# Early loads, two embeddings multiplied ahead and a gather order of its own at the entry of a decoder layer's last stage

## The chip, the core and the metric

The kernel runs on one core of one Trainium2 chip. The metric is device microseconds (us) of one execution; a time is given as the median of three timed runs. The trace comes from one further execution under the hardware profiler. TensorE is PE in the rows (PEld is its weight load), VectorE is DVE, ScalarE is ACT, GpSimd is POOL and SyncE is SP; a "q" behind a name (SPq, POOLq) marks the engine's sequencer, which issues DMAs.

## The reference, cut to what matters

One layer of a hybrid decoder over 2048 prompt rows and 8 sample rows, model width 1024. The mixer and the 32 experts come first; the change is in what follows them:

```python
def trunk_layer(x, p, ...):
    mix, new_state = parallel_mixer(rmsnorm(x, g_mix), ...)
    h = x + mix
    h = h + hier_moe(rmsnorm(h, g_ffn), ...)          # top-2 of 8 experts in one of 4 groups
    h = h + sigmoid(h @ w_pg) * rmsnorm(p @ w_ple_l, ple_g)
    return h, new_state
y_prompt = rmsnorm(hp, final_norm_g)
```

Here `p` has 256 columns, `w_ple` is 256x1024 and `w_pg` (in the kernel `w_ple_gate`) is 1024x1024. All is float32.

## The kernel before, in words

The program has four stages with a barrier of all engines between them: projections and the recurrent head, the chunk head with routing, the experts, and a last stage. A float32 product with large weights is made of three matmuls in a faster type: each weight matrix is split into a high and a low part (ACT copies the high part, DVE subtracts it for the low part), and so is the activation. The split weights lie in four slots `w_hi`/`w_lo`; slots 0 and 1 live through the whole program, slots 2 and 3 until the last stage.

**Experts (L1850 to L2120).** SP streams each expert's three matrices into `raw[0..2]`, one half at a time, each half as soon as DVE has split the last content (`lo_ready`). POOL gathers the token rows of a block into `rows_in`; PE transposes and multiplies; ACT stores the result to `y_dram` (L2052). Behind the last expert SP loads the two halves of `w_ple_gate` into `raw[0]` and `raw[1]` (L1957), which ACT and DVE split as if they were a further expert's. The stage ends when ACT has seen its last store land (L2077).

**Last stage (L2126 to L2342).** 17 tiles of 128 rows (the last has 8), worked off by `tiles(tile)` on each engine: a hardware loop over pairs of tiles and three tiles written out behind it. For tile t, with b its parity:

- SP loads `h_in[b]` (512 KB) and `p_in[b]` (128 KB); POOL gathers the two experts' rows `y1[b]`, `y2[b]` from `y_dram` (two indirect DMAs at L2213, 512 KB each).
- DVE's `combine(t)` (L2306, L2308) makes `h2` out of them, in two instructions, and counts `h2_ready`.
- PE's `transposes(t)` (L2244, and L2246 for p) wait for `h2_ready`; ACT's and DVE's `hT_half` copy the results out as a high and a low part (L2276 for p, L2278, L2314).
- PE's `tile(t)`: the embedding p @ `w_ple` (L2254, 8 matmuls in plain float32 into banks `L`), the gate's first half (L2261, 24 matmuls into `G[0]`), `transposes(t + 1)`, and the gate's second half (24 matmuls into `G[1]`).
- ACT squares the embedding for its norm (L2284, L2285) and takes the tanh of each gate half (L2288); DVE multiplies (`em1` at L2321, L2326), adds (L2328), does `combine(t + 2)`, and then, when POOL has the norm's factor, scales the output (L2335), which SP stores.

So the order on PE per tile is embedding, gate half, transposes of the next tile, gate half. `combine(t + 2)` stands on DVE behind tile t's last sum and ahead of tile t's output.

At the stage's entry SP issues seven loads in one go: tile 0's h and p, `w_ple` (1 MB), the two gain vectors `pleg_b` and `fing_b` broadcast to all partitions (512 KB each), tile 1's h and p (L2198 to L2203). POOL issues the four gathers of tiles 0 and 1 one behind the other (L2235, L2236).

Of the kernel before, what the change touches and what calls it, by code (L numbers as in the profile page):

```python
# [20 lines left out]
P = 128  # L21
# [57 lines left out]
def program(nc, a, o):  # L79
    with ExitStack() as whole:  # L80
# [37 lines left out]
        w_lo = [keep(f"w_lo{s}", [P, PART], F32R) for s in range(2)]  # L118

# [13 lines left out]
        with ExitStack() as body:  # L133
# [3 lines left out]
            with ExitStack() as mix_scope:  # L137
# [113 lines left out]
                with ExitStack() as one_scope:  # L251
# [3 lines left out]
                    raw_all = s1("raw_all", [P, RING * PIECE])  # L255
# [799 lines left out]
                with ExitStack() as two_scope:  # L1055
                    def s2(name, shape, dt=F32):
# [15 lines left out]
                    hn = s2("hn", [P, D])  # L1072
                    hnT = s2("hnT", [P, KD, P])
# [9 lines left out]
                    dec = s2("dec", [P, 32 + 6 * VI + 5 * P + 3 * CPIECE])  # L1083
# [10 lines left out]
                              dec[:, 32 + 6 * VI + 5 * P:32 + 6 * VI + 5 * P + D]]  # L1094
# [756 lines left out]
            lo_ready = sem("lo_ready")  # L1851
            with ExitStack() as expert_scope:
# [273 lines left out]
        with ExitStack() as late:  # L2126
            def sb(name, shape, dt=F32):
# [5 lines left out]
            p_in = [sb(f"p_in{b}", [P, PLE]) for b in range(2)]  # L2133
            yi = [sb(f"yi{b}", [P, 2], I32) for b in range(2)]

            w_ple = sb("w_ple", [P, KP, D])
            pleg_b = sb("pleg_b", [P, D])
            fing_b = sb("fing_b", [P, D])
            late_loaded = sem("late_loaded")
# [17 lines left out]
            (yi_ready, h2_part, h2_ready, tp3, hT_hi_ready, hT_lo_ready, pT_ready, ple_mm, gate_mm, ple_sq, gate_tanh,  # L2157
             ple_rstd, em1, em2, h3_ready, h3_sq, h3_rstd, out_ready, out_stored, pl_steps, p3_steps) = [sem(n) for n in (
                "yi_ready h2_part h2_ready tp3 hT_hi_ready hT_lo_ready pT_ready ple_mm gate_mm ple_sq gate_tanh "
# [7 lines left out]
            def tiles(tile):  # L2167

                def loop(eng):
                    with eng.Fori(0, NT // 2 - 1) as pair:  # L2170
                        for b in range(2):
                            tile(pair * 2 + b, pair, b, P, P, P)
                    tile(NT - 2, NT // 2 - 1, 0, P, P, NS)
                    tile(NT - 1, NT // 2 - 1, 1, P, NS, 0)
                    tile(NT, NT // 2, 0, NS, 0, 0)
                return loop

            with nc.Block() as block:  # L2178
                p_rows = a["p_prompt"][0].rearrange("b s d -> (b s) d")
# [3 lines left out]
                def _(sp_):  # L2183
                    def load(t, b, r):
                        sp_.dma_start(h_in[b][0:r, :], h_dram[bass.ds(t * P, r), :]).then_inc(hp_sem[b], 16)
                        src = p_rows[bass.ds(t * P, P), :] if r == P else a["p_sample"][0].rearrange("b s d -> (b s) d")
                        sp_.dma_start(p_in[b][0:r, :], src).then_inc(hp_sem[b], 16)

                    def tile(t, turn, b, r, r1, r2):
                        if r2:  # L2190
                            sp_.wait_ge(h2_ready, t + 1)
                            sp_.wait_ge(tp3, t + 1)
# [15 lines left out]
                def _(pool):  # L2208
# [26 lines left out]
                    gather(0, 0, P)  # L2235
                    gather(1, 1, P)  # L2236
# [3 lines left out]
                def _(pe):  # L2240
                    def transposes(t, b, r):
                        pe.wait_ge(h2_ready, t + 1)
                        for k in range(KD):
                            pe.transpose(T[k // 4][:, (k % 4) * P:(k % 4) * P + r], h2[b][0:r, k * P:(k + 1) * P], ident[0:r, 0:r])  # L2244
                        for k in range(KP):
                            ins = pe.transpose(PT[:, k * P:k * P + r], p_in[b][0:r, k * P:(k + 1) * P], ident[0:r, 0:r])  # L2246
                        ins.then_inc(tp3, 1)

                    def tile(t, turn, b, r, r1, r2):
                        pe.wait_ge(pT_ready, t + 1)  # L2250
                        for n in range(2):
                            pe.wait_ge(em1, 2 * t + 1 + n)
                            for k in range(KP):
                                ins = pe.matmul(L[n][0:r, :], pT[b][:, k, 0:r], half(w_ple[:, k, :], n), start=(k == 0), stop=(k == KP - 1))  # L2254
                        ins.then_inc(ple_mm, 1)
                        pe.wait_ge(hT_lo_ready, 2 * t + 2)
# [15 lines left out]
                def _(act):  # L2272
                    def hT_half(t, b, r):
                        quarter = lambda bank: bank[:, :].rearrange("p (k n) -> p k n", k=4)[:, :, 0:r]
                        act.wait_ge(tp3, t + 1)
                        act.activation(pT[b][:, :, 0:r], quarter(PT)[:, 0:KP, :], ACT.Copy).then_inc(pT_ready, 1)  # L2276
# [3 lines left out]
                    def tile(t, turn, b, r, r1, r2):  # L2280
# [3 lines left out]
                        act.activation(half(junk3, 0, r), L[0][0:r, :], ACT.Square, accum_out=st3[0:r, 0:1]).then_inc(ple_sq, 1)  # L2284
                        act.activation(half(junk3, 1, r), L[1][0:r, :], ACT.Square, accum_out=st3[0:r, 1:2]).then_inc(ple_sq, 1)  # L2285
# [8 lines left out]

                    hT_half(0, 0, P)
# [3 lines left out]
                def _(dve):  # L2299
                    STT = dve.scalar_tensor_tensor  # L2300

                    def combine(t, turn, b, r):
                        dve.wait_ge(hp_sem[b], 32 * turn + 32)
# [13 lines left out]
                    def tile(t, turn, b, r, r1, r2):  # L2317

                        for n in range(2):
                            dve.wait_ge(gate_tanh, 2 * t + n + 1)  # L2320
                            STT(half(emb, n, r), half(tg, n, r), 1.0, L[n][0:r, :], ALU.add, ALU.mult).then_inc(em1, 1)  # L2321
# [19 lines left out]
                    dve.wait_ge(late_loaded, 48)  # L2341
# [29 lines left out]
```

## Time and profile before

| | |
|---|---|
| time, median of three runs (lowest to highest) | 2317.01 us (2316.78 to 2321.98) |
| profiled execution, own time | 2317.24 us |
| its span in the trace | 2315.6 us (1.64 us lie around it) |
| PE busy | 2183.1 us, 94% of the span |
| DVE busy | 1486.7 us, 64% |
| ACT busy | 973.8 us, 42% |
| last stage, from SP's first load (2022.06) to the end | 293.5 us |

The trace is read from the end back: the chain of waits says what released each step of the last stage, the timeline of one engine says when its instructions began and what the idle time before them ended with, and the table by stretches gives TensorE's granted clock (1.00 is the upper of its two levels, 2.4 GHz, and 0.50 the lower, 1.2 GHz) and the bytes moved.

### The profile page before, as it was taken

The page shows a single profiled execution, that of the slowest core. Times are in us where ns is not written, and L with a number is a line of the kernel's source. Part 1 is how long each engine was busy: PE and PEld are TensorE (multiplying, and loading weights), DVE is VectorE, ACT ScalarE, POOL GpSimd, SP SyncE. Part 2 cuts the span into 40 slices and gives each one's busy share as a digit, 9 for nine tenths or more (in the row PEclk, how much of TensorE's full clock was granted, in tenths as well). Part 3 has the DMA queues.
Part 4 walks back from the last instruction along what each step waited for, and adds up shares of the span by engine and source line. Part 5 has one row for each costly group of instructions (what it writes and reads, how often), then busy time and mean ns, then how long its engine had stood idle before and what let it go on. Part 6 is the DMA issues. An engine that isn't in the chain of part 4 may idle for free. (4 is left out here: it accounts for less than half of the span.)

```text
span 2315.6 us, 33758 instructions
## 1 busy us (share of the span) xinstructions
PE 2183.1 (94%) x10675; PEld 1797.2 (78%) x10676; DVE 1486.7 (64%) x2860; ACT 973.8 (42%) x1567; POOL 413.0 (18%) x571
## 2 busy tenths in 40 slices
PE   6999999999899999993889999999999999879998
PEld 5888888887688888882778888888888888657775
DVE  4787778777556666555545466686666676845564
ACT  4433343334332222221535355565555565623332
POOL 1121101010234332432000000000000000023332
PEclk9999999999899999996999999999999999989999
DMA  6101111122634333222795668797776777844431
GB/s 225 58 36 64 63 47 48 63 96 68 189 104 135 123 138 114 101 78 99 282 373 194 243 229 323 259 397 277 272 272 240 293 287 301 300 147 154 153 129 56
DMA packets 160328, 407.09 MB, mean 176 GB/s; under 512 B 18835, under 2 KB 22347, under 8 KB 160014
## 3 DMA queue, kind: packets, MB, share of 16 engines
q1 hardware_dynamic: 138518, 337.17, 40.5%
q0 software_dynamic: 14560, 43.11, 5.6%
q10 hardware_dynamic: 7200, 26.22, 2.8%
q8 instruction: 22, 0.36, 0.1%
q14 instruction: 28, 0.23, 0.0%
HBM read 330.12 MB, written 84.82 MB: 179 GB/s over the span
## 5 line engine op out<-in xcount | busy, mean ns | idle before, releaser
L2095 DVE TENSOR_TENSOR w_lo<-raw,w_hi 128x2048 fp32r<-128x2048 f32 x196 | 434.9, 2286 | 49.6 <-ACT w_hi L2031 49.6
L2031 ACT ACTIVATE w_hi<-raw 128x2048 fp32r<-128x2048 f32 x196 | 358.6, 1929 | 27.5 <-DMA raw<-in_w 27.5
L224 PE MATMUL bank<-w_hi,mix_x 128*128 128x512 f32 x816 | 337.2, 413 | 6.9 <-DVE w_lo L207 3.1
L226 PE MATMUL bank<-w_hi,mix_x 128*128 128x512 f32 x816 | 327.7, 402 | 0.0
L225 PE MATMUL bank<-w_lo,mix_x 128*128 128x512 f32 x816 | 326.2, 400 | 0.0
L1996 PE MATMUL bank<-w_hi,x_hi 128*128 128x512 f32 x784 | 305.9, 390 | 2.1 <-DVE x_lo L2087 2.1
L1998 PE MATMUL bank<-w_hi,x_lo 128*128 128x512 f32 x784 | 305.9, 390 | 0.0
L1997 PE MATMUL bank<-w_lo,x_hi 128*128 128x512 f32 x784 | 305.7, 390 | 0.0
L224 PEld LDWEIGHTS bank<-w_hi,mix_x 128*128 128x128 f32 x816 | 159.3, 195 | 40.3 <-issue 3.9
L226 PEld LDWEIGHTS bank<-w_hi,mix_x 128*128 128x128 f32 x816 | 157.9, 193 | 35.3
L225 PEld LDWEIGHTS bank<-w_lo,mix_x 128*128 128x128 f32 x816 | 159.3, 195 | 31.0
L1996 PEld LDWEIGHTS bank<-w_hi,x_hi 128*128 128x128 f32 x784 | 147.7, 188 | 33.2 <-issue 2.5
L1998 PEld LDWEIGHTS bank<-w_hi,x_lo 128*128 128x128 f32 x784 | 147.6, 188 | 30.7
L1997 PEld LDWEIGHTS bank<-w_lo,x_hi 128*128 128x128 f32 x784 | 147.6, 188 | 30.6
L2014 PE MATMUL bank<-w_hi,hidT_hi 128*128 128x512 f32 x392 | 157.6, 402 | 12.5 <-ACT hidT_hi L2031 12.4
L2015 PE MATMUL bank<-w_lo,hidT_hi 128*128 128x512 f32 x392 | 153.7, 392 | 0.0
L2100 DVE SCALAR_TENSOR_TENSOR up<-tanh_h,bank 128x512 f32<-128x512 f32 x49 | 33.4, 683 | 168.0 <-ACT tanh_h L2057 168.0
L1969 POOL DMA_INDIRECT rows_in<-hn_dram,entry x50 | 50.3, 1005 | 450.8 <-PE bank L1987 410.8
L2031 ACT ACTIVATE hidT_hi<-bank 128x256 fp32r<-128x256 f32 x98 | 34.2, 383 | 218.1 <-PE bank L2004 218.1
L2261 PE MATMUL bank<-w_hi,hT_hi 128*128 128x512 f32 x272 | 113.8, 419 | 0.0
L839 DVE SCALAR_TENSOR_TENSOR qkT<-qkin,cwt,qkT 128x128 f32<-128x128 f32 x384 | 111.5, 353 | 3.4
L238 POOL TENSOR_SCALAR stat<-stat 128x4 f32<-128x4 f32 (+3 forms) x67 | 14.4, 215 | 538.1 <-ACT junk L697 286.4
(306 smaller groups left out, 3987.5 us busy)
## 6 DMA issues: line engine op xcount, KB each, us to landing
raw<-in_w SPq DMA_DIRECT2D x192, 1024.0 KB, 9.3
y_dram<-y_sb ACTq DMA_DIRECT2D x50, 512.0 KB
xT_dram<-mix_x SPq DMA_DIRECT2D x34, 512.0 KB, 3.5
mix_x<-xT_dram SPq DMA_DIRECT2D x34, 512.0 KB, 4.5
raw_all<-in_w_in SPq DMA_DIRECT2D x24, 512.0 KB, 5.7
small<-in_x_prompt SPq DMA_DIRECT2D x16, 512.0 KB
xr_sb<-in_x_prompt SPq DMA_DIRECT2D x16, 512.0 KB
h_dram<-h_sb SPq DMA_DIRECT2D x16, 512.0 KB
```

The lines of the kernel that those rows point to most:

```text
L224: pe.matmul(bank[:, :], x_hi[:, k, :], wh[:, k, :], start=(k == 0), stop=False)
L225: pe.matmul(bank[:, :], x_hi[:, k, :], wl[:, k, :], start=False, stop=False)
L226: ins = pe.matmul(bank[:, :], x_lo[:, k, :], wh[:, k, :], start=False, stop=(k == KD - 1))
L839: st.do(STT(cv[:, k, :], src, cwt[:, k, j:j + 1], cv[:, k, :], ALU.mult, ALU.add))
L1996: pe.matmul(bank[:, :], x_hi[:, k, :], wh[:, k, :], start=(k == 0), stop=False)
L1997: pe.matmul(bank[:, :], x_hi[:, k, :], wl[:, k, :], start=False, stop=False)
L1998: ins = pe.matmul(bank[:, :], x_lo[:, k, :], wh[:, k, :], start=False, stop=(k == KD - 1))
L2014: pe.matmul(Y[n][:, :], hidT_hi[:, k, :], wh[:, k, cols], start=(k == 0), stop=False)
L2015: pe.matmul(Y[n][:, :], hidT_hi[:, k, :], wl[:, k, cols], start=False, stop=False)
L2031: return act.activation(out, in_, ACT.Copy)
L2095: dve.tensor_tensor(w_lo[slot(j, m)][:, cols], raw[m][:, cols], w_hi[slot(j, m)][:, cols].bitcast(F32), ALU.subtract).then_inc(lo_ready, 1)
L2261: ins = pe.matmul(G[n][:, :], x[b][:, k, :], w[n][:, k, :], start=(k == 0 and p == 0), stop=(k == KD - 1 and p == 2))
```

## The change

A buffer `shared` of 20 KB per partition is allocated at the start and held throughout. It takes the place of `raw_all` in the first stage, of `hn`, `hnT` and `dec` in the second, of `raw[2]` and `rows_in` in the experts' stage, and of `w_ple`, `pleg_b`, `p_in` and `fing_b` in the last. All that is allocated behind it lies at other addresses than before.

- SP loads `w_ple`, `pleg_b` and the p rows of tiles 0 and 1 in the experts' block, behind the halves of `w_ple_gate`, once DVE has split the last expert's third matrix. `fing_b` lies where `rows_in` was and is loaded at the last stage's entry.
- At that entry SP loads tile 0's h, waits for tile 0's two gathers, then loads tile 1's h and `fing_b`. POOL waits likewise before it issues tile 1's gathers.
- PE transposes p for tiles 0 and 1 and multiplies both embeddings before `transposes(0)`; tile 1's goes into the gate's banks `G`, from which ACT copies it to a new tile `pre`. ACT and DVE read tile 1's embedding from `pre`. PE's `tile(0)` and `tile(1)` hold no embedding any more, and `tile(0)` waits for the copies.
- The p rows get their own semaphores (`pp_sem`, `ptp`) and their transposes stand behind those of h, from tile 2 on.
- Tiles 0 and 1 are written out ahead of the loop on every engine.

```diff
+        shared = keep("shared", [P, RING * PIECE])
...
-                    raw_all = s1("raw_all", [P, RING * PIECE])
+                    raw_all = shared
...
-                    hn = s2("hn", [P, D])
-                    hnT = s2("hnT", [P, KD, P])
+                    hn = shared[:, 4 * D:5 * D]
+                    hnT = shared[:, 3 * D:4 * D].rearrange("p (k n) -> p k n", k=KD)
...
-                raw = [eb(f"raw{m}", [P, PART]) for m in range(PARTS)]
+                raw = [eb(f"raw{m}", [P, PART]) for m in range(PARTS - 1)] + [shared[:, 0:PART]]
...
-                rows_in = eb("rows_in", [P, D])
+                rows_in = shared[:, PART:PART + D]
...
+                        sp_.wait_ge(lo_ready, 2 * parts_before(NE - 1, 2) + 2)
+                        sp_.dma_start(w_ple, a["w_ple"][0].rearrange("(k p) n -> p k n", p=P)).then_inc(late_loaded, 16)
+                        sp_.dma_start(pleg_b, a["ple_norm_g"][0, :].partition_broadcast(P)).then_inc(late_loaded, 16)
+                        for b in range(2):
+                            sp_.dma_start(p_in[b], p_rows[b * P:(b + 1) * P, :]).then_inc(pp_sem[b], 16)
                         sp_.wait_ge(spare_filled, (MAXBLK + 1) * 16)
...
-                    with eng.Fori(0, NT // 2 - 1) as pair:
+                    for b in range(2):
+                        tile(b, 0, b, P, P, P)
+                    with eng.Fori(1, NT // 2 - 1) as pair:
...
-                    load(0, 0, P)
-                    for dst, src in ((w_ple[:, :, :], a["w_ple"][0].rearrange("(k p) n -> p k n", p=P)),
-                                     (pleg_b[:, :], a["ple_norm_g"][0, :].partition_broadcast(P)),
-                                     (fing_b[:, :], a["final_norm_g"].partition_broadcast(P))):
-                        sp_.dma_start(dst, src).then_inc(late_loaded, 16)
-                    load(1, 1, P)
+                    load_h(0, 0, P)
+                    sp_.wait_ge(yg_sem[0], 32)
+                    load_h(1, 1, P)
+                    sp_.dma_start(fing_b, a["final_norm_g"].partition_broadcast(P)).then_inc(gain_loaded, 16)
...
                     gather(0, 0, P)
+                    hold(pool, yg_sem[0], 32)
                     gather(1, 1, P)
...
+                        if not isinstance(t, int) or t > 1:
+                            embed(t, b, r, L)
                         pe.wait_ge(hT_lo_ready, 2 * t + 2)
                         pe.wait_ge(lo_ready, 2 * PG_PARTS)
+                        if isinstance(t, int) and t == 0:
+                            pe.wait_ge(pre_ready, 2)
                         for n in range(2):
+                            if early(t):
+                                pe.wait_ge(gate_tanh, n + 1)
...
+                                if not isinstance(t, int) or t > 0:
+                                    p_transposes(t + 1, turn + b, 1 - b, r1)
...
+                    for b in range(2):
+                        p_transposes(b, 0, b, P, (PT, PS[7])[b])
+                    pe.wait_ge(late_loaded, 32)
+                    embed(0, 0, P, L)
+                    embed(1, 1, P, G)
                     transposes(0, 0, P)
-                    pe.wait_ge(late_loaded, 48)
                     tiles(tile)(pe)
...
+                    for b in range(2):
+                        pT_copy(b, b, P, (PT, PS[7])[b])
+                    act.wait_ge(ple_mm, 2)
+                    for n in range(2):
+                        act.activation(half(pre, n), G[n][:, :], ACT.Copy).then_inc(pre_ready, 1)
                     hT_half(0, 0, P)
```

## Rows read from the trace of the kernel before

**Rows 1.** Chain that ended last, from 2024 us: start us, us, engine, output, line, count
```profile
2024.38 11.15 DMA y<-y_dram,yi
2035.65 1.30 DVE hs L2306
...
2038.31 1.97 PE bank L2244 x8
2040.28 0.44 PE bank L2246 x2
...
2041.27 6.31 PE bank L2254 x8
2047.58 5.50 PE bank L2261 x24
2053.08 0.87 PE bank L2244 x8
...
2054.17 5.47 PE bank L2261 x24
2059.64 3.43 PE bank L2254 x8
...
2075.09 3.43 PE bank L2254 x8
```

**Rows 2.** Timeline of SP's queue at the entry: start us, us of the issue, what
```profile
2022.06 0.34 SPq L2185 DMA_DIRECT2D h_in<-h_dram  x1
...
2022.92 0.43 SPq L2202 DMA_DIRECT2D w_ple<-in_w_ple  x1
```

**Rows 3.** Gathers y: landing of all 34, of those issued 2024.38, then 2040.78
```profile
DMA to landing us min/median/max: 4.3/7.3/12.1
...
DMA to landing us min/median/max: 11.2/11.2/11.2
...
DMA to landing us min/median/max: 6.1/6.1/6.1
```

**Rows 4.** DMA issues on the page: count, KB each, median us to landing
```profile
w_ple<-in_w_ple SPq DMA_DIRECT2D x1, 1024.0 KB, 8.8
```

**Rows 5.** Stretches: us, busy PE PEld DVE ACT POOL, granted clock, DMA share, GB/s
```profile
2022.00:2024.00 2.00, 0.00 (x0) 0.00 (x0) 0.00 (x0) 0.00 (x0) 1.07 (x2) 0.67 0.48 145
...
2032.00:2034.00 2.00, 0.00 (x0) 0.00 (x0) 0.00 (x0) 0.00 (x0) 0.00 (x0) 0.50 1.01 406
...
2046.00:2048.00 2.00, 2.00 (x6) 0.91 (x6) 0.00 (x0) 0.39 (x1) 0.00 (x0) 0.86 0.10 34
```

**Rows 6.** Timeline of DVE at the last expert and in tile 0
```profile
1997.15 13.30 DVE L2095 TENSOR_TENSOR w_lo<-raw,w_hi 128x2048 fp32r<-128x2048 f32 x6 [1.00 <-ACT w_hi L2031]
...
2065.35 1.28 DVE L2308 SCALAR_TENSOR_TENSOR hs<-y,wtok,hs 128x1024 f32<-128x1024 f32 x1 [0.15 <-DVE hs L2306]
```

**Rows 7.** Timeline of ACT and DVE behind tile 0's transposes
```profile
2041.02 1.08 ACT L2278 ACTIVATE hT_hi<-bank 128x512 fp32r<-128x512 f32 x2
...
2041.65 1.29 DVE L2314 TENSOR_TENSOR hT_lo<-bank,hT_hi 128x512 fp32r<-128x512 f32 x2 [3.39 <-ACT hT_hi L2278]
```

**Rows 8.** Timeline of PE in an earlier stage, behind an idle gap
```profile
619.51 1.76 PE L231 MATMUL bank<-ident,mix 128*128 128x128 f32 x8 [2.38 <-DVE mix L1505]
```

**Rows 9.** Stretches around that gap, columns as in Rows 5
```profile
618.00:620.00 2.00, 0.49 (x3) 0.49 (x4) 1.97 (x4) 0.56 (x1) 0.36 (x1) 0.95 0.44 135
...
626.00:628.00 2.00, 2.00 (x9) 1.61 (x8) 0.94 (x1) 1.03 (x1) 0.99 (x1) 0.85 0.96 193
```

**Rows 10.** Timeline of POOL: tile 2's gathers behind the first h2
```profile
2038.51 0.18 POOL L2210 COPY yi<-yrow 128x2 int32 x1 [9.98 <-DVE hs L2308]
...
2040.78 0.93 POOL L2213 DMA_INDIRECT y<-y_dram,yi  x1 [0.30 <-issue]
```

**Rows 11.** Timeline at an earlier stage's entry: SP's and PE's first instruction
```profile
600.63 0.33 SPq L1173 DMA_DIRECT2D mix<-ha_dram  x1
...
600.67 1.09 PE L1367 MATMUL bank<-ident,th 128*128 128x128 f32 x4 [3.50 <-PEq L1053]
```

**Rows 12.** One line of the experts: duration ns min/median/max, first and last start
```profile
L1996 PE MATMUL bank<-w_hi,x_hi x784: 389/389/791, 1107.3 to 2009.9; 128*128 128x512 f32 x196
```

More of the change, by code:

```diff
@@ L1082, in program @@
                     CPIECE = VC * P
-                    dec = s2("dec", [P, 32 + 6 * VI + 5 * P + 3 * CPIECE])
+                    dec = shared[:, 0:32 + 6 * VI + 5 * P + 3 * CPIECE]
                     G = lambda c, w=1: dec[:, c:c + w]
@@ L1093, in program @@
                     by_way = [hn[:, :], hnT[:, :, :].rearrange("p k n -> p (k n)"), h_sb[:, :], xr_sb[:, :],
-                              dec[:, 32 + 6 * VI + 5 * P:32 + 6 * VI + 5 * P + D]]
+                              shared[:, D:2 * D]]
                     o_raw = [sem(f"o_raw{i}") for i in range(len(by_way))]
@@ L1851, in program @@
             lo_ready = sem("lo_ready")
+            late_loaded = sem("late_loaded")
+            pp_sem = [sem(f"pp_loaded{b}") for b in range(2)]
+            w_ple = shared[:, 0:KP * D].rearrange("p (k n) -> p k n", k=KP)
+            pleg_b = shared[:, 2 * D:3 * D]
+            p_in = [shared[:, 3 * D + b * PLE:3 * D + (b + 1) * PLE] for b in range(2)]
+            fing_b = shared[:, 4 * D:5 * D]
+            p_rows = a["p_prompt"][0].rearrange("b s d -> (b s) d")
             with ExitStack() as expert_scope:
@@ L2132, in program @@
             y2 = [sb(f"y2_{b}", [P, D]) for b in range(2)]
-            p_in = [sb(f"p_in{b}", [P, PLE]) for b in range(2)]
+            pre = sb("pre", [P, D])
             yi = [sb(f"yi{b}", [P, 2], I32) for b in range(2)]
[L2136 to L2139, printed above, removed]
+            gain_loaded = sem("gain_loaded")
             PG_PARTS = NE * PARTS + 2
@@ L2176, in tiles, with early @@
                 return loop
+            def early(t):
+                return isinstance(t, int) and t == 1
             with nc.Block() as block:
-                p_rows = a["p_prompt"][0].rearrange("b s d -> (b s) d")
                 y_out = o["y_p"].rearrange("b s d -> (b s) d")
@@ L2183, in _, with load_h @@
                 def _(sp_):
+                    def load_h(t, b, r):
+                        sp_.dma_start(h_in[b][0:r, :], h_dram[bass.ds(t * P, r), :]).then_inc(hp_sem[b], 16)
                     def load(t, b, r):
-                        sp_.dma_start(h_in[b][0:r, :], h_dram[bass.ds(t * P, r), :]).then_inc(hp_sem[b], 16)
+                        load_h(t, b, r)
                         src = p_rows[bass.ds(t * P, P), :] if r == P else a["p_sample"][0].rearrange("b s d -> (b s) d")
-                        sp_.dma_start(p_in[b][0:r, :], src).then_inc(hp_sem[b], 16)
+                        sp_.dma_start(p_in[b][0:r, :], src).then_inc(pp_sem[b], 16)
                     def tile(t, turn, b, r, r1, r2):
@@ L2191, in tile @@
                             sp_.wait_ge(h2_ready, t + 1)
-                            sp_.wait_ge(tp3, t + 1)
+                            sp_.wait_ge(ptp, t + 1)
                             load(t + 2, b, r2)
@@ L2240, in _, with p_transposes @@
                 def _(pe):
+                    def p_transposes(t, turn, b, r, bank=PT):
+                        pe.wait_ge(pp_sem[b], 16 * turn + 16)
+                        for k in range(KP):
+                            ins = pe.transpose(bank[:, k * P:k * P + r], p_in[b][0:r, k * P:(k + 1) * P], ident[0:r, 0:r])
+                        ins.then_inc(ptp, 1)
                     def transposes(t, b, r):
@@ L2243, in transposes, with embed, tile @@
                         for k in range(KD):
-                            pe.transpose(T[k // 4][:, (k % 4) * P:(k % 4) * P + r], h2[b][0:r, k * P:(k + 1) * P], ident[0:r, 0:r])
-                        for k in range(KP):
-                            ins = pe.transpose(PT[:, k * P:k * P + r], p_in[b][0:r, k * P:(k + 1) * P], ident[0:r, 0:r])
+                            ins = pe.transpose(T[k // 4][:, (k % 4) * P:(k % 4) * P + r], h2[b][0:r, k * P:(k + 1) * P], ident[0:r, 0:r])
                         ins.then_inc(tp3, 1)
-                    def tile(t, turn, b, r, r1, r2):
+                    def embed(t, b, r, banks):
                         pe.wait_ge(pT_ready, t + 1)
                         for n in range(2):
-                            pe.wait_ge(em1, 2 * t + 1 + n)
+                            if not early(t):
+                                pe.wait_ge(em1, 2 * t + 1 + n)
                             for k in range(KP):
-                                ins = pe.matmul(L[n][0:r, :], pT[b][:, k, 0:r], half(w_ple[:, k, :], n), start=(k == 0), stop=(k == KP - 1))
+                                ins = pe.matmul(banks[n][0:r, :], pT[b][:, k, 0:r], half(w_ple[:, k, :], n), start=(k == 0), stop=(k == KP - 1))
                         ins.then_inc(ple_mm, 1)
+                    def tile(t, turn, b, r, r1, r2):
+                        if not isinstance(t, int) or t > 1:
+                            embed(t, b, r, L)
                         pe.wait_ge(hT_lo_ready, 2 * t + 2)
                         pe.wait_ge(lo_ready, 2 * PG_PARTS)
+                        if isinstance(t, int) and t == 0:
+                            pe.wait_ge(pre_ready, 2)
                         for n in range(2):
+                            if early(t):
+                                pe.wait_ge(gate_tanh, n + 1)
                             for k in range(KD):
@@ L2272, in _, with pT_copy @@
                 def _(act):
+                    def pT_copy(t, b, r, bank=PT):
+                        act.wait_ge(ptp, t + 1)
+                        src = bank[:, 0:PLE].rearrange("p (k n) -> p k n", k=KP)
+                        act.activation(pT[b][:, :, 0:r], src[:, :, 0:r], ACT.Copy).then_inc(pT_ready, 1)
                     def hT_half(t, b, r):
                         quarter = lambda bank: bank[:, :].rearrange("p (k n) -> p k n", k=4)[:, :, 0:r]
+                        if not isinstance(t, int) or t > 1:
+                            pT_copy(t, b, r)
                         act.wait_ge(tp3, t + 1)
-                        act.activation(pT[b][:, :, 0:r], quarter(PT)[:, 0:KP, :], ACT.Copy).then_inc(pT_ready, 1)
                         for n in range(2):
@@ L2283, in tile @@
                             act.wait_ge(h3_sq, t)
-                        act.activation(half(junk3, 0, r), L[0][0:r, :], ACT.Square, accum_out=st3[0:r, 0:1]).then_inc(ple_sq, 1)
-                        act.activation(half(junk3, 1, r), L[1][0:r, :], ACT.Square, accum_out=st3[0:r, 1:2]).then_inc(ple_sq, 1)
+                        for n in range(2):
+                            if early(t):
+                                act.wait_ge(pre_ready, n + 1)
+                            act.activation(half(junk3, n, r), half(pre, n) if early(t) else L[n][0:r, :], ACT.Square,
+                                           accum_out=st3[0:r, n:n + 1]).then_inc(ple_sq, 1)
                         for n in range(2):
@@ L2293, in tile @@
                         act.activation(junk3[0:r, :], h3[0:r, :], ACT.Square, accum_out=st3[0:r, 4:5]).then_inc(h3_sq, 1)
+                    for b in range(2):
+                        pT_copy(b, b, P, (PT, PS[7])[b])
+                    act.wait_ge(ple_mm, 2)
+                    for n in range(2):
+                        act.activation(half(pre, n), G[n][:, :], ACT.Copy).then_inc(pre_ready, 1)
                     hT_half(0, 0, P)
@@ L2302, in combine @@
                     def combine(t, turn, b, r):
-                        dve.wait_ge(hp_sem[b], 32 * turn + 32)
+                        dve.wait_ge(hp_sem[b], 16 * turn + 16)
                         dve.wait_ge(yg_sem[b], 32 * turn + 32)
@@ L2320, in tile @@
                             dve.wait_ge(gate_tanh, 2 * t + n + 1)
-                            STT(half(emb, n, r), half(tg, n, r), 1.0, L[n][0:r, :], ALU.add, ALU.mult).then_inc(em1, 1)
+                            STT(half(emb, n, r), half(tg, n, r), 1.0, half(pre, n) if early(t) else L[n][0:r, :], ALU.add, ALU.mult).then_inc(em1, 1)
                             if n == 0 and r1:
@@ L2340, in _ @@
                     combine(1, 0, 1, P)
-                    dve.wait_ge(late_loaded, 48)
+                    dve.wait_ge(late_loaded, 32)
+                    dve.wait_ge(gain_loaded, 16)
                     tiles(tile)(dve)
```

4 lines of the change are left out of this document (2 added, 2 removed).

## Prediction

> **What bounds the kernel now.** I read the chain of waits first, from its end back. The reader is to see that in the last stage it runs through PE without a break, 15.45 us per tile: 5.47 + 0.87 + 0.22 + 5.47 + 3.43; only the entry holds something else. There tile 0's second gather takes 11.15 us, two DVE instructions follow, then cold transposes, and tile 0's embedding takes 6.31 us where the later ones take 3.43 [rows 1]. So the change can gain at the entry and in tiles 0 and 1, not in the fifteen tiles behind, whose work on PE stays the same.
>
> Next the issues and landings say why the gather is slow. From 2022.06 on SP has seven loads in flight, some 3.3 MB, beside 2 MB of POOL's four gathers [rows 2]; tile 0's second gather lands after 11.2 us, while of all 34 the quickest took 4.3, and one issued at 2040.78, beside one pair of h and p loads, 6.1 [rows 3]. The DMA engines were full (share 1.01, 406 GB/s) in that stretch [rows 5]. Last, the granted clock: it fell from the upper to the lower level within 2022 to 2024 (mean 0.67) and was back at the upper one at 2046.6, since 0.86 over 2 us is 0.56 us low and 1.44 high [rows 5]. That is 5.3 us after the first embedding matmul at 2041.27 [rows 1].
>
> **The change part by part.** All sums are against the profiled execution's own 2317.24 us (span 2315.6 and 1.64 around it), 0.23 above the median.
>
> **Early loads.** SP issues `w_ple`, `pleg_b` and p behind the halves of `w_ple_gate`, when DVE has done four of the six subtractions that began at 1997.15, thus at about 2006 [rows 6]. They are 1.8 MB; at 406 GB/s [rows 5] they need 4.5 us, and `w_ple` itself took 8.8 us at the entry's worst [rows 4], so they are in by 2015, 7 us before they are needed. On SP's queue only the final wait of the block stands behind them. I cost them at nothing; without that cover the embeddings would start 9 us later.
>
> **Gather order.** Ahead of tile 0's gathers only tile 0's h is left, 512 KB instead of 3.3 MB. For the second gather's landing the bounds are 4.3 and 6.1 us [rows 3]; I take 5.0, as little runs beside it: it lands at 2029.4 instead of 2035.5. From landing to the first transpose the trace shows 2.8 us (2035.53 to 2038.31) [rows 1], so `h2` of tile 0 is ready at 2032.2.
>
> **Embeddings ahead.** PE now has work at once. p's two transposes took 0.44 us and another 0.55 passed until the first embedding matmul [rows 1]; from 2022.1 that gives 2023.2. Sixteen matmuls follow: 6.31 / 8 = 0.79 us each at the low clock, 3.43 / 8 = 0.43 at the high one [rows 1]. All low they end at 2035.8, all high at 2030.1. With the clock rising 5.3 us after the first, as before, 6.7 are done by 2028.5, and the other 9.3 take 4.0: end at 2032.5. That is just behind `h2`, so the embeddings, not the gathers, release the transposes; a gather earlier than 5.0 us gains nothing more.
>
> **From there to the gate.** Transposes 0.87 at the high clock [rows 1], to 2033.4. On ACT, two copies to `pre` stand ahead of the two `hT_hi` copies; each pair is 1.08 us [rows 7], so ACT is done at 2034.8, and DVE's last half ends 0.8 later as before (2042.94 against 2042.10) [rows 7]: the gate starts at 2035.6. Both pairs were covered by the embedding before and are now on the path. Gate half, transposes, gate half are 5.5 + 0.87 + 5.47, with 0.3 for the pipeline's end: done at 2047.7 at the high clock.
>
> **The clock in that gap.** PE idles about 2.2 us between transposes and gate. In an earlier stage an idle time of 2.38 us ahead of 619.51 [rows 8] made the clock fall (0.95 in 618 to 620), and it rose again only at 626.6 [rows 9]. Such a fall at the gate's start costs, for 3.4 to 6.7 us at the low level, where a matmul takes 0.79 / 0.43 = 1.84 times as long, 46% of that: 1.6 to 3.1 us; no fall costs 0. I take 1.6, the middle: tile 0's gate ends at 2049.3. Before, it ended at 2059.64 [rows 1]. **Gain at tile 0: 10.3 us.**
>
> **Tile 1** has no embedding, which takes out 3.43. But what is late next? `transposes(2)`, in the middle of tile 1, need `combine(2)`, which DVE ended at 2066.63 [rows 6], 7.0 us after tile 0's gate (2059.64). PE used to reach them after 3.43 + 5.47 = 8.9 us; now it does after 5.47. It waits 1.5 us. **Gain: 1.9 us.** From tile 2 on the embedding is back, and with it the slack of 1.9 us; p's transposes only change places with those of h.
>
> **The new waits.** POOL's wait for tile 0's gathers holds back tile 1's: copy and issue start 0.3 us behind the landing, and the second gather is issued 2.3 us later [rows 10], at 2032.0. SP's wait likewise holds back tile 1's h and `fing_b`. Beside tile 1's gathers run h of tile 1, `fing_b` and, from `h2` on, h and p of tile 2: more than beside the 6.1 us row, less than beside the 12.1 [rows 3]. With 7 us they land at 2039.0; `combine(1)` (2.8) is done at 2041.8, and PE asks for it after the first gate half at 2041.1, or 2042.7 with the clock low. I cost it at nothing; with 12.1 us it would be 4 us.
>
> **Moved memory.** The stages ahead have the same instructions; the matmuls of the experts that read slots 0 and 1 and those that read 2 and 3 show one duration, 389 ns as least and median [rows 12]. I take nothing.
>
> Sum: 10.3 + 1.9 = 12.2 us; 2317.24 - 12.2 = 2305.0, and by the median 2304.8.
>
> **Rivals.**
>
> *The clock stays up* through the gap: another 1.6 us, 2303.2. For it, the gap before 2035.6 is bordered by dense matmuls; against it, [rows 8, 9].
>
> *Tile 1's gathers come late*: with 12.1 us from issue, PE's first gate half is followed by 4 us of waiting: 2308.8. For it, both of tile 1's gathers took about that before; against it, 5.4 MB were in flight then and some 3 now.
>
> *The embeddings are slower*: the clock rises only behind them, so they end at 2035.8: 3.3 us, 2308.1. Against it, the clock rose in the midst of eight such matmuls [rows 1, 5]. Or PE starts late. At the stage's entry PE is now the first to be needed, and its first instructions must be at hand. At an earlier entry PE's first instruction came 0.04 us behind SP's [rows 11], which speaks against a delay; the nearest price is the quickest gather's landing, 4.3 us [rows 3]: at most 2309.1. The Trainium skill ("Runtime: NRT & Kernel Launch", section "Instruction fetch mechanics") states that a taken branch to a target outside the fetched window forces a DMA fetch of the page first; by that rule this entry would pay such a fetch. No row here shows one at an entry where PE has work at once.
>
> *The loads aren't early in fact*, as when SP's wait passes late: the embeddings begin with `w_ple` at 2031.7 as before, all the rest 8 us later: 2313. Against it, DVE's row at 1997 to 2010 [rows 6].
>
> *Slower than before: moved memory.* Slots 2 and 3 and most tiles lie 20 KB further. If matmuls on moved slots ran slower by 7 ns each, half of the experts' 3528 matmuls (49 blocks of 72) would lose 12.2 us and cancel the gain; at twice that the kernel takes 2317 us and more. Against it, equal durations for the slots now [rows 12], which differ in place already.
>
> **How the numbers follow.** The forecast, with the clock falling or half falling, 0.55 at 2304.8; the clock stays up 0.18 (2303.2 or a little less); late gathers 0.12 (2308.8); slow embeddings or a late PE 0.09 (2308.1 to 2309.1); loads not early 0.03 (2313); moved memory 0.03. The range takes in the first four: its lower end is the forecast without the fall (1.6), with the embeddings hidden behind the earliest `h2` (0.9), and without the wait in tile 1 (1.3 of its 1.5): 2301.0; its upper end the late gathers or late PE, 2309.1. A measurement of this kernel can tell about 0.3%, 7 us, from no change. Faster by that means under 2310.1: 0.93. Within: 0.05. Slower: 0.02.
>
> **What would show it.** Tile 0's second gather lands 4.3 to 6.1 us after its issue; 16 embedding matmuls begin near 2023.2 and end near 2032.5, before the first `transposes`; the gate's first matmul near 2035.6; a stretch at the low clock behind it; a PE wait of about 1.5 us ahead of the transposes within tile 1, put down to DVE's L2308; 15.45 us per tile from tile 2 on; the experts' matmuls still at 389 ns. The prediction is wrong if PE waits long within tile 0 (tile 1's gathers), if the embeddings start late, or if the stages ahead take another time than now.

## The result and the profile after

The changed kernel takes 2302.93 us (median of four runs, 2301.72 to 2305.2) beside 2317.56 for the kernel before in the same comparison: a ratio of 0.9939, 95% interval 0.9927 to 0.9951, thus 14.1 us (11.4 to 16.9) less. Forecast were 12.2 us and 2304.8 us, in a range of 2301.0 to 2309.1.

The profiled execution took 2305.2 us, its span 2303.6. Since the moment at which the last stage begins differs by several us from execution to execution, I compare that stage by itself, from SP's first load in it to the end of the span: 2303.6 - 2022.29 = 281.3 us, against 293.5 before. That is 12.2 us.

The chain of waits after, start us, us, engine, output, line, count, answers to [rows 1]:

```profile
2024.61 5.42 DMA y<-y_dram,yi
...
2030.14 1.30 DVE hs L2358
...
2031.46 1.29 DVE hs L2360
...
2032.81 1.11 PE bank L2269 x8
...
2033.93 0.60 ACT hT_hi L2322
...
2034.56 1.30 DVE hT_lo L2366 x2
...
2035.91 7.35 PE bank L2293 x24
2043.25 0.87 PE bank L2269 x8
2044.13 5.47 PE bank L2293 x24
...
2054.87 1.29 DVE hs L2360
...
2056.21 1.09 PE bank L2269 x8
2057.31 0.22 PE bank L2263 x2
2057.52 5.48 PE bank L2293 x24
2063.00 3.43 PE bank L2278 x8
```

Tile 0's gather is down from 11.15 to 5.42 us, no embedding (L2278) stands in front of tile 0's gate (L2293) or tile 1's, and tile 1's gate is through at 2063.00 instead of 2075.09. Two things have come in: the gate's first half takes 7.35 us instead of 5.5, and the chain leaves PE once, through DVE's `combine` at 2054.87. PE's own timeline shows why; the brackets are the idle time before and its releaser:

```profile
2022.33 0.63 PE L2263 MATMUL bank<-ident,shared 128*128 128x128 f32 x4 [3.84 <-PEq L1935]
2023.26 8.65 PE L2278 MATMUL bank<-shared,hz 128*128 128x512 f32 x16 [0.30 <-issue]
2032.81 1.09 PE L2269 MATMUL bank<-ident,hs 128*128 128x128 f32 x8 [0.90 <-DVE hs L2360]
2035.91 0.50 PE L2293 MATMUL bank<-w_hi,hT_hi 128*128 128x512 f32 x1 [2.01 <-DVE hT_lo L2366]
...
2056.21 1.09 PE L2269 MATMUL bank<-ident,hs 128*128 128x128 f32 x8 [1.19 <-DVE hs L2360]
```

The sixteen embedding matmuls (records of the trace) fill PE from 2023.26 to 2031.91. PE then waits 0.90 us for tile 0's `h2`, 2.01 for the copies, and in tile 1 1.19 for tile 2's `h2`. The stretches (busy PE, PEld, DVE, ACT, POOL, granted clock, DMA share, GB/s) answer to [rows 5]:

```profile
2026.00:2028.00 2.00, 2.00 (x6) 0.97 (x5) 0.00 (x0) 0.00 (x0) 0.00 (x0) 0.90 0.91 344
...
2034.00:2036.00 2.00, 0.09 (x1) 0.10 (x1) 1.29 (x2) 2.00 (x6) 1.19 (x3) 1.00 0.94 349
2036.00:2038.00 2.00, 2.00 (x6) 1.57 (x7) 0.00 (x0) 0.17 (x2) 1.70 (x2) 0.66 1.01 366
2038.00:2040.00 2.00, 2.00 (x6) 1.56 (x5) 0.00 (x0) 0.00 (x0) 1.25 (x5) 0.50 1.00 391
2040.00:2042.00 2.00, 2.00 (x10) 1.64 (x10) 1.76 (x2) 0.00 (x0) 0.00 (x0) 0.99 0.66 268
```

The clock rose at 2026.4 (0.90 over 2 us is 0.4 us low), in the midst of the embeddings, and fell again at 2036.6, 0.7 us behind the idle time ahead of the gate, until 2040.0: some 3.4 us.

### The profile page after: what moved, and what is told of

Its sections match the earlier page's. It is cut to its first block and busy times, and to the rows that moved or that the text cites. A ratio compares the mean times of both kernels' runs of the same rounds, so it can differ in the third digit from the quotient of the medians.

```text
span 2303.6 us, 33708 instructions
## 1 busy us (share of the span) xinstructions
PE 2183.3 (95%) x10675; PEld 1797.0 (78%) x10676; DVE 1487.3 (65%) x2860; ACT 974.8 (42%) x1569; POOL 416.4 (18%) x571
## 5 line engine op out<-in xcount | busy, mean ns | idle before, releaser
L2110 DVE TENSOR_TENSOR w_lo<-raw,w_hi 128x2048 fp32r<-128x2048 f32 x132 | 296.5, 2286 | 49.2 <-ACT w_hi L2046 49.2
L2046 ACT ACTIVATE w_hi<-raw 128x2048 fp32r<-128x2048 f32 x132 | 247.1, 1929 | 25.9 <-DMA raw<-in_w 25.7
L2110 DVE TENSOR_TENSOR w_lo<-shared,w_hi 128x2048 fp32r<-128x2048 f32 x64 | 143.6, 2284 | 0.0
L1984 POOL DMA_INDIRECT shared<-hn_dram,entry x50 | 51.2, 1024 | 452.5 <-PE bank L2002 411.9
L2046 ACT ACTIVATE w_hi<-shared 128x2048 fp32r<-128x2048 f32 x64 | 119.4, 1929 | 0.0
L2293 PE MATMUL bank<-w_hi,hT_hi 128*128 128x512 f32 x272 | 114.0, 419 | 2.0 <-DVE hT_lo L2366 2.0
```

The source lines that it names most:

```text
L1984: pool.indirect_dma_start(out=rows_in[:, :], out_offset=None, in_=hn_dram[0:NT * P + NS, :], in_offset=bass.IndirectOffsetOnAxis(ap=entry[ ...
L2046: return act.activation(out, in_, ACT.Copy)
L2110: dve.tensor_tensor(w_lo[slot(j, m)][:, cols], raw[m][:, cols], w_hi[slot(j, m)][:, cols].bitcast(F32), ALU.subtract).then_inc(lo_ready, 1)
L2293: ins = pe.matmul(G[n][:, :], x[b][:, k, :], w[n][:, k, :], start=(k == 0 and p == 0), stop=(k == KD - 1 and p == 2))
```

## The experiments

The last stage in every profile, from SP's first load to the end of the span, beside the ratio of each comparison:

| kernel | first load | span | last stage | median | ratio to before, interval |
|---|---|---|---|---|---|
| before | 2022.06 | 2315.6 | 293.5 | 2317.56 | |
| memory only | 2022.61 | 2315.2 | 292.6 | 2317.59 | 0.9999 (0.9990 to 1.0008) |
| loads only | 2023.49 | 2309.5 | 286.0 | 2312.26 | 0.9980 (0.9971 to 0.9989) |
| no gather order | 2023.44 | 2306.4 | 283.0 | 2308.45 | 0.9961 (0.9949 to 0.9973) |
| one embedding ahead | 2022.81 | 2306.6 | 283.8 | 2309.14 | 0.9962 (0.9949 to 0.9975) |
| changed | 2022.29 | 2303.6 | 281.3 | 2302.93 | 0.9939 (0.9927 to 0.9951) |
| changed, again | 2022.05 | 2303.6 | 281.6 | 2305.17 | 0.9941 (0.9928 to 0.9954) |
| changed, third time | 2024.27 | 2305.2 | 280.9 | 2305.48 | 0.9945 (0.9933 to 0.9958) |
| POOL ahead | 2027.76 | 2309.0 | 281.2 | 2305.25 | 0.9949 (0.9935 to 0.9963) |
| long fill | 2025.13 | 2305.7 | 280.6 | 2307.3 | 0.9953 (0.9940 to 0.9966) |
| short fill | 2021.06 | 2301.6 | 280.5 | 2304.11 | 0.9946 (0.9932 to 0.9960) |
| tile 1's transposes late | 2022.73 | 2301.9 | 279.2 | 2304.03 | 0.9946 (0.9932 to 0.9960) |
| all three | 2023.06 | 2301.2 | 278.1 | 2301.14 | 0.9932 (0.9917 to 0.9946) |
| all three, again | 2022.05 | 2300.1 | 278.1 | 2302.73 | 0.9934 (0.9920 to 0.9948) |

The first load comes anywhere from 2021.06 to 2027.76, with nothing changed ahead of it among the changed kernel's variants; this is why medians of 4 to 12 runs part these kernels no finer than 2 to 3 us, and why I go by the last stage's own length, of which each profile gives one value (280.9 to 281.6 us in the changed kernel's three).

**Theory:** tile 0's gathers, through `h2`, release the gate's start, the embeddings ahead lie beside them, and what is lost is the clock's fall in the gap and the wait in tile 1. **Rivals:** moved memory; embeddings that set the start themselves; gathers that only compete with each other.

**Memory only.** The kernel before with `shared` in place of the tiles, an unused tile where `pre` lies, loads and order as before.

```diff
+        shared = keep("shared", [P, RING * PIECE])
...
-                    raw_all = s1("raw_all", [P, RING * PIECE])
+                    raw_all = shared
...
-            w_ple = sb("w_ple", [P, KP, D])
+            w_ple = shared[:, 0:KP * D].rearrange("p (k n) -> p k n", k=KP)
```

> The kernel before with the buffer held throughout and all tiles at the changed kernel's addresses, but its loads, gathers and embeddings as they were. My theory: addresses cost nothing, 2317 us as before (within 1 us), the experts' matmuls at 389 ns. Rival: moved memory is worth some of the 14 us or costs some: outside of 2315 to 2319 us.

No difference: ratio 0.9999. One line of the experts, with its durations in ns (min, median, max), is that of [rows 12]:

```profile
L1998 PE MATMUL bank<-w_hi,x_hi x784: 389/389/791, 1106.1 to 2010.4; 128*128 128x512 f32 x196
```

The rival on the slower side falls. The addresses are neither gain nor loss, to within the interval's 2 us.

**The changed kernel again,** unchanged, as a measure.

> The changed kernel itself, once more, as the measure for the other three on this chip. If the 3.5 us between its slowest execution (2305.2 us, the profiled one) and its quickest (2301.7) are the granted clock in the gap between tile 0's transposes and its gate, a profile without the fall shows the gate's first half at 5.5 us instead of 7.35 us and the entry some 1.7 us shorter. If the spread has another place, tile 0 takes the same in every profile. Median expected 2302 to 2304 us.

Its profile shows the same fall (gate's first half 7.37 us); its median of 2305.17 us lies above the 2302 to 2304 expected. The spread of the first comparison isn't shown to be the clock's: the fall was there in all three profiles of the changed kernel, while the stage's first load moved by 2 us among them.

**No gather order.** Both waits for tile 0's gathers out.

```diff
-                    sp_.wait_ge(yg_sem[0], 32)
...
-                    hold(pool, yg_sem[0], 32)
```

> The changed kernel without the two waits for tile 0's gathers: SP's loads of h and the final gain and POOL's four gathers are issued in one go; early loads and embeddings ahead stay. My theory: 3.7 MB instead of 1.6 compete with tile 0's gathers, the second lands about 8 us after its issue instead of 5.4, and since it and not the embeddings releases the transposes (in the changed kernel they waited 0.9 us for h2), all comes about 2.6 us later: 2305.5 us. Rival: the embeddings, as I predicted, set the transposes, and two thirds of the delay are hidden: under 2304 us. A second rival: tile 1's gathers then come so early that the order costs more than it gives: under 2302 us.

Tile 0's second gather landed 7.1 us after its issue, by the chain:

```profile
2025.76 7.13 DMA y<-y_dram,yi
```

In PE's timeline the embeddings are done, and it waits for `h2`:

```profile
2024.65 9.21 PE L2276 MATMUL bank<-shared,hz 128*128 128x512 f32 x16
2035.67 1.10 PE L2267 MATMUL bank<-ident,hs 128*128 128x128 f32 x8 [1.80 <-DVE hs L2358]
```

The landing was 1.7 us later than in the changed kernel, not 2.6 as expected, and the gate's start, counted from the first load, is 1.7 us later (15.3 us against 13.6). The last stage is 1.4 to 2.1 us longer than in the changed kernel's three profiles; the median is 3.3 us up. The gathers release the start, against my prediction's reading, and the order pays, by some 1.7 us in the stage; by the ratio it is 0.0020, with intervals that overlap.

**POOL ahead.** Only POOL's wait out; SP's stays.

```diff
-                    hold(pool, yg_sem[0], 32)
```

> The changed kernel without POOL's wait alone: tile 1's gathers are issued right behind tile 0's, in the same queue; SP still holds back its loads. Theory: a gather queued behind another doesn't take bytes from it, so tile 0's second gather still lands about 5.4 us after its issue and tile 1's h2 is ready 3 us or more earlier than in the changed kernel; the last stage takes 281.4 us as before, since that h2 was just in time. Rival: the two pairs share the engines, the landing takes 7 us as without any order: 283 us.

Tile 0's gathers landed 4.6 and 5.3 us after their issues; the second, by the chain:

```profile
2030.09 5.34 DMA y<-y_dram,yi
```

Tile 1's `h2` was ready at 2043.76, 4.9 us before PE asked for it, and the stage took 281.2 us. So of the two waits only SP's earns something: tile 1's gathers, issued behind tile 0's on POOL's queue, didn't delay them, while SP's loads, the only difference to the run before, did (7.13 us). In the ten profiles with SP's wait the second gather landed after 4.6 to 5.4 us. This kernel's median of 2305.25 comes with a profile whose last stage began 5 us late; against the changed kernel's first profile, half of the 5 us are there at the first matmul of the experts' line in [rows 12] (1110.5 instead of 1107.9), the rest at its last (2015.5 instead of 2010.1). What makes this scatter stays open.

**Loads only.** The early loads; each embedding at its old place, no order.

```diff
-                        if not isinstance(t, int) or t > 1:
-                            embed(t, b, r, L)
+                        embed(t, b, r, L)
...
-                    embed(0, 0, P, L)
-                    embed(1, 1, P, G)
```

> The early loads alone: no embedding ahead (each at its old place), no order of the gathers; p's transposes of tiles 0 and 1 stay ahead. Theory: tile 0's gathers compete with 1.8 MB less and land 4 us earlier than before, and all the rest follows as before, cold embedding included: last stage 293.5 - 4.1 = 289.4 us; then the embeddings ahead are worth 6.4 us (to 283.0) and the order 1.5. Rival: without the order the loads gain nothing, for the gathers compete with each other: 292 us or more.

PE's timeline, h's transposes of tile 0 and its embedding:

```profile
2035.81 1.94 PE L2267 MATMUL bank<-ident,hs 128*128 128x128 f32 x8 [11.66 <-DVE hs L2350]
2037.54 4.08 PE L2276 MATMUL bank<-shared,hz 128*128 128x512 f32 x8
```

The chain, with tile 0's second gather and the embedding:

```profile
2025.81 7.13 DMA y<-y_dram,yi
...
2037.75 3.87 PE bank L2276 x8
```

The transposes begin 12.3 us after the stage's first load instead of 16.25: the 4 us came, and the rival of gathers that only compete with each other (292 us or more) falls. But the stage is 7.5 us shorter, not 4.1. I had left out that p's transposes and their copy no longer stand between h's transposes and the embedding (1.0 us: it follows at once), and here the clock rose in the midst of the embedding, which took 3.87 us by the chain instead of 6.31. By the stage the loads give 7.5 of the 12.2 us, 2.4 of that by where the clock rose; whether that is chance or comes of the gap that is gone, no run shows. By the ratio they give 0.0020 of about 0.006, so their share is settled no better than between a third and 60%.

**One embedding ahead.** Tile 1's at its old place; no `pre`.

```diff
-                    embed(1, 1, P, G)
...
-                        act.activation(half(pre, n), G[n][:, :], ACT.Copy).then_inc(pre_ready, 1)
```

> The changed kernel with only tile 0's embedding ahead; tile 1's stands at its old place, and no copies to the extra tile are made. Theory: tile 1 takes 3.4 us more and waits 1.2 less, so 2.2 us; and with one embedding PE is done 3 us before tile 0's h2, idles, and does tile 0's transposes at the low clock, another 1 us: last stage 284.6 us. Rival (my prediction's reading): the embeddings and the copies of the second set the gate's start, and without them it starts about 1 us earlier: 282.6 us.

PE's timeline: the one embedding, tile 0's transposes, the gate's first matmul:

```profile
2023.77 5.37 PE L2278 MATMUL bank<-shared,hz 128*128 128x512 f32 x8 [0.30 <-issue]
2033.13 1.09 PE L2269 MATMUL bank<-ident,hs 128*128 128x128 f32 x8 [4.00 <-DVE hs L2354]
2036.24 0.80 PE L2291 MATMUL bank<-w_hi,hT_hi 128*128 128x512 f32 x1 [2.01 <-DVE hT_lo L2360]
```

PE waits 4.00 us for `h2` now, and the gate starts 13.4 us after the first load, 13.6 in the changed kernel. That 0.2 is the landing, 5.23 us instead of 5.42: the second embedding and its copies don't set the gate's start, and the rival falls. The second embedding is worth the 3.4 us that tile 1 is spared, less the wait of 1.2, and it keeps PE busy: here the clock had fallen within 2034 to 2036 already (mean 0.63). The transposes weren't slower for it (1.09 us, against what I expected); the gate's first half was, with 8.10 us. The stage is 2.5 us longer, 283.8 instead of the 284.6 expected.

**Fill, long and short.** Four, then two matmuls into an unread bank between tile 0's transposes and its gate.

```diff
                     transposes(0, 0, P)
+                    for _ in range(2):
+                        pe.matmul(PS[7][:, :], pT[0][:, 0, :], half(w_ple[:, 0, :], 0), start=True, stop=True)
                     tiles(tile)(pe)
```

> The changed kernel with four more matmuls (1.7 us, into a bank that nobody reads) between tile 0's transposes and its gate, so that PE idles no longer than 0.5 us there. Theory: the clock stays up and the gate's first half takes 5.5 us instead of 7.35, but DVE's sum for tile 1 was ready only 0.3 us before PE asked for it, so PE now waits some 1.4 us ahead of tile 1's transposes: in the profile about 0.4 us gained, in the median nothing. Rival: only the clock counts, 1.8 us gained against a profile with the fall. Second rival: the fall isn't caused by the gap, and the gate is as slow as before.

Four lasted 3.60 us, twice what I had reckoned (each counts as two), and pushed the gate back 1.4 us; the clock stayed up, and the stage took 280.6 us, 0.7 to 1.0 less than in the changed kernel's first two profiles. The median is 2.1 us above that of the changed kernel beside it, by ratios whose intervals overlap. Two fit:

> As the kernel with four matmuls in the gap, but with two: a plain float32 matmul is two records of 0.43 us in the trace, so four lasted 3.4 us and pushed the gate back by 1.4. Two last 1.7 us and end before the gate can start. The measure is the last stage alone, from SP's first load in it to the end of the span (before 293.5 us, changed kernel 281.3 and 281.6). Theory: the clock stays up, the gate's first half takes 5.5 instead of 7.35 us, but PE then asks for tile 1's h2 before it is ready and waits 1.0 to 1.5 us: 280.8 to 281.3. Rival: no such wait, 279.7.

PE's timeline: the fill, the gate's first matmul, tile 1's transposes:

```profile
2032.19 1.88 PE L2308 MATMUL bank<-shared,hz 128*128 128x512 f32 x4
2034.37 0.50 PE L2293 MATMUL bank<-w_hi,hT_hi 128*128 128x512 f32 x1 [0.29 <-DVE hT_lo L2368]
2041.09 1.09 PE L2269 MATMUL bank<-ident,hs 128*128 128x128 f32 x8 [0.99 <-DVE hs L2362]
```

The granted clock of the same kernel, columns as above:

```profile
2036.00:2038.00 2.00, 2.00 (x11) 1.65 (x10) 0.00 (x0) 0.00 (x0) 0.82 (x2) 1.00 1.04 411
```

The idle time before the gate is 0.29 us, the clock stays at 1.00, and PE then waits 0.99 us for tile 1's `h2`, which without the fall is asked for too early, as the theory said. What the fall costs shows in the all-three kernel below, where the gate's first half starts behind the same 0.29 us and nothing waits behind it: 5.74 us with the clock up against 7.35 with the fall, thus 1.6 us. (The 5.5 us of before are those of a half that follows other matmuls without idle time.) The gathers held back take 1.0 of the 1.6 again. With a gate that starts 0.3 us sooner after the first load, since the gather landed after 5.08 us, 0.8 is left; the stage's 280.5 us are 0.3 below the range expected.

A rival to the gap behind the transposes is PE's wait ahead of them (0.90 us in the changed kernel). It falls: with four fill matmuls PE waited 0.73 us there and the clock stayed up, and in the next run it didn't wait there and the clock fell.

**Tile 1's transposes late.** Tile 2's h transposes behind tile 1's second gate half; ACT's and DVE's copies likewise.

```diff
                             if n == 0 and r1:
-                                transposes(t + 1, 1 - b, r1)
+                                if not early(t):
+                                    transposes(t + 1, 1 - b, r1)
...
+                        if early(t):
+                            transposes(t + 1, 1 - b, r1)
```

> The changed kernel with tile 2's transposes behind tile 1's second gate half instead of between the halves (p's stay between). Theory: the 1.2 us for which PE waits there for DVE's combine go away and nothing else comes late, for tile 2's embedding covers the copies: last stage 280.2 us. Rival: the wait only moves, to tile 2's gate or to tile 2's h2: 281.4 us.

PE's timeline, tile 0's transposes and the gate's first matmul:

```profile
2032.44 1.09 PE L2269 MATMUL bank<-ident,hs 128*128 128x128 f32 x8
...
2035.54 0.50 PE L2293 MATMUL bank<-w_hi,hT_hi 128*128 128x512 f32 x1 [2.01 <-DVE hT_lo L2369]
```

The wait in tile 1 is gone and nothing else came late; the stage took 279.2 us, 2.1 less than the changed kernel's first profile and 1.0 less than expected. 1.2 are the wait. The rest is the entry: tile 0's second gather landed 4.6 us after its issue in that execution, `h2` was there when the embeddings ended, and the transposes followed them at once (2032.44, no idle time), 9.7 us after the first load instead of 10.5. The gate's first half took 7.39 us: the fall was there as before.

**All three** (two fill matmuls, POOL ahead, late transposes), twice.

> The three together: two matmuls in the gap, tile 1's gathers issued without POOL's wait, tile 2's transposes behind tile 1's gate. Theory: with tile 1's gathers early the clock's 1.8 us are kept in full, and tile 1's wait is gone: last stage 281.4 - 1.8 - 1.2 = 278.4 us. Rival: gathers sharing the engines take back 1.5: 279.9.

> Two matmuls in the gap, tile 1's gathers without POOL's wait, tile 2's transposes behind tile 1's gate, once more beside the changed kernel: last stage 278.2 us, 3.2 less than the changed kernel's, and the median less by about as much. Rival: the gain lies within the spread of the stages ahead, medians equal within 1 us.

PE's timeline in the second: the gate's first matmul, tile 1's transposes, tile 2's:

```profile
2035.50 0.50 PE L2292 MATMUL bank<-w_hi,hT_hi 128*128 128x512 f32 x1 [0.29 <-DVE hT_lo L2370]
2041.08 1.03 PE L2268 MATMUL bank<-ident,hs 128*128 128x128 f32 x8
...
2058.55 1.04 PE L2268 MATMUL bank<-ident,hs 128*128 128x128 f32 x8
```

The gate's first half by its chain:

```profile
2035.50 5.74 PE bank L2292 x24
```

278.1 us both times, no wait of PE in tiles 0 and 1 behind the gate's first matmul. Beside the changed kernel on the same chip:

> The changed kernel beside the other three, as their measure on this chip: last stage 281.4 us, median 2302 to 2306.

2302.73 against 2305.48, 2.75 us less, by the stage 2.9. By the stage and by both its ratios it is the quickest version run here, though the intervals of the two ratios on this chip (0.9920 to 0.9948 and 0.9933 to 0.9958) overlap.

## Why the prediction was right, point by point

- **Early loads.** SP issued them at 2006.3 to 2008.2, forecast 2006; PE never waited for them. They were costed at nothing, and rightly: at the end of the experts' stage they don't show either, as 12.2 us pass from the last start of the line in [rows 12] to SP's first load, before (2009.9 to 2022.06) and after (2010.1 to 2022.29).
- **Gather order.** Landing 5.42 us after the issue, forecast 5.0. The wait put on POOL contributes nothing, SP's does all; where the clock stays up, POOL's costs 1.0 us.
- **Embeddings ahead.** Forecast 2023.2 to 2032.5 (the terms named for the start come to 2023.1), measured 2023.26 to 2031.9: the clock was back up 3.1 us after the first matmul, not 5.3. The step that failed is what I drew from it, that they and not the gathers release the transposes: `h2` was ready at 2032.74, forecast 2032.2, and PE waited 0.90 us for it. It is a near tie: 0.20 us of waiting in the third profile, none in the one with the landing at 4.6 us. "A gather earlier gains nothing more" was wrong by up to 0.8 us.
- **To the gate.** Forecast start 2035.6, measured 2035.91. ACT's copies to `pre` weren't on the path, as they ended before the transposes did; PE's wait for `h2` took their place.
- **The clock in the gap.** Forecast a fall that costs 1.6 us, beside 0.3 for the pipeline's end; 7.35 us against the 5.74 of the same half with the clock up is 1.6, and 5.74 against 5.5 is most of the 0.3. Of the two durations that it was reckoned from, 3.4 us stands in none of the prediction's rows, but it is what was measured here. The fill shows that the gap is its cause. The rival that it stays up, 0.18, didn't come in any of the changed kernel's three profiles.
- **Tile 1.** Forecast a wait of 1.5 us for DVE's `combine(2)`, measured 1.19; DVE's pause between the sum and the combine, 0.34 us before, was gone. The experiment that moves the transposes shows it.
- **The new waits.** `h2` of tile 1 was ready at 2042.80, PE asked for it at 2043.25 by the chain. The forecast was 2041.8: the second gather was issued at 2033.90, 1.9 us later than forecast, and landed after 6.2 us, not 7. The lateness was hidden by the fallen clock alone: with the clock up PE waits 0.99 us.
- **Moved memory.** Nothing, as costed.
- **The rest.** 15.45 us per tile from tile 2 on (2063.00 to 2078.45), as before.

DVE's timeline before, at `combine(2)`, with the pause named under tile 1:

```profile
2063.91 1.28 DVE L2306 SCALAR_TENSOR_TENSOR hs<-y,wtok,h_in 128x1024 f32<-128x1024 f32 x1 [0.34 <-DVE hs L2328]
```

Against its own profile the sum is right to the tenth (12.2 us), in part because errors met: tile 0's gate ended at 2049.60 and not at 2049.3, and tile 1's wait was 0.3 shorter. Against the medians the kernel gained 14.1 us, and of the 2 us between I can't say which part lies in the last stage; the later comparisons (0.9941 and 0.9945) put the gain at 13.7 and 12.7 us.

The Trainium skill ("Runtime: NRT & Kernel Launch", section "Instruction fetch mechanics") states that a taken branch to a target outside the fetched window forces a fetch of the target's page before execution goes on. The trace shows no delay from one at this entry: PE's first instruction came at 2022.33, 0.04 us behind SP's first load at 2022.29. A fetch hidden in PE's idle 3.84 us before that wouldn't show, and whether the entry is such a branch no run here tells.

## What to carry to other kernels

At a stage's entry, list every transfer in flight beside the one that is waited for, and move those that can be loaded earlier; then give the idle engine work that needs only them. Where an engine is relieved of work, ask at once which producer had its slack there: here each saving uncovered a wait of 1 us (DVE's combine in tile 1, tile 1's gathers in tile 0). When a change is of the size of the scatter ahead of it, measure the stage it touches from a fixed event of its own.

## What the runs showed of the hardware

- Behind 1.1 us of transposes and an idle time of TensorE of 2.0 us the granted clock fell from 2.4 to 1.2 GHz for about 3.4 us, in all six profiles with both embeddings ahead and that gap (gate's first half 7.34 to 7.40 us, against 5.74 with the clock up: 1.6 us). With the idle time cut to 0.29 us it stayed up, and so it did around the idle time of 1.19 us in the changed kernel's tile 1 (mean 1.00 from 2054 to 2060).
- Gathers queued on POOL's queue behind others didn't delay them (4.6 and 5.3 us to landing with two more behind, 5.1 and 5.4 without), while the loads that SP issued beside them did (7.0 and 7.1 us).
- Two plain float32 matmuls of 128x512 are four records of 0.43 us each with the clock up: 1.88 us in the trace, with the last one's end.
